# Encoder layer on eight cores: row-pair transposes one unit later, value and weight loads at other steps

## The edit

Five things are changed. In the gated stage PE transposes a pair at `pair_at(job, un, 2)` instead of 1 and DVE evicts it at 3 instead of 2; units of group 0 with i = 2 or 3 wait for the evictions of their own rows. In attention, SP loads the next values at other steps. Pool loads w1 to w3 of the first job only after rows 6, 9 and 11 are normalised; and it loads the key/query weights of head pairs 2 and 3 and both halves of the output weights (w = 8 to 11) only after step 5 of head pair 0, 1, 2 and 3.

```diff
--- before.py
+++ after.py
@@ -525,8 +525,6 @@
                         load_gain(job + 1)
                         for i in range(1, 3):
                             load_x(job + 1, tiles[i], i)
-                    if 0 < hp < 4 and n == 0:
-                        load_far_mid(job, hp, 1)
                     for bt in range(3):
                         for to in range(1, 4):
                             if N == NSTEP * (to - 1) + fill_plan(job, to - 1)[1][bt] + TURN + 2:
@@ -534,11 +532,13 @@
                     for bt in range(3):
                         if hp < 3 and n == fill_plan(job, hp)[1][bt] + 1:
                             rope_gather(job, hp + 1, bt)
-                    if hp < 3 and n == 9:
+                    if 0 < hp < 4 and n == 4:
+                        load_far_mid(job, hp, 1)
+                    if hp < 3 and n == 6:
                         load_near_last(job, hp + 1)
-                    if hp < 3 and n == 16:
+                    if hp < 3 and n == 11:
                         load_far_mid(job, hp + 1, 0)
-                    if hp < 3 and n == 20:
+                    if hp < 3 and n == 22:
                         load_near_first(job, hp + 1)
                 for i in range(3, min(EARLY + 3, len(tiles))):
                     load_x(job + 1, tiles[i], i)
@@ -591,7 +591,9 @@
             e.dma_start(out=cb[:], in_=cmatd[:, :]).then_inc(sem["ld_cb"], 16)
             m.put("ld_cb", "cb", 16)
             blank_rows(0)
-            for w in range(4):
+            load_w(0, 0)
+            for w in range(1, 4):
+                e.wait_ge(sem["dve_norm"], m.at("dve_norm", ("hb", 0, (6, 9, 11)[w - 1])))
                 load_w(0, w)
             k = 0
             for job in range(NJOB):
@@ -631,9 +633,11 @@
                 e.wait_ge(sem["pe_proj"], m.at("pe_proj", ("g", job, 15)))
                 load_w(job, 7)
                 e.wait_ge(sem["pe_proj"], m.at("pe_proj", ("kq", job, 0, len(kq_chunks(job)) - 1)))
+                e.wait_ge(sem["pe_pv"], m.at("pe_pv", (job, 0, 5, 1)))
                 load_w(job, 8)
                 for hp in range(3):
                     e.wait_ge(sem["pe_proj"], m.at("pe_proj", ("kq", job, hp + 1, len(kq_chunks(job)) - 1)))
+                    e.wait_ge(sem["pe_pv"], m.at("pe_pv", (job, hp + 1, 5, 1)))
                     load_w(job, 9 + hp)
                 if job + 1 < NJOB:
                     blank_rows(job + 1)
@@ -934,6 +938,8 @@
                         e.wait_ge(sem[ld], m.at(ld, (job, g)))
                     if un >= 2:
                         e.wait_ge(sem["dve_c1"], m.at("dve_c1", (job, un - 2)))
+                    if g == 0 and i in (2, 3):
+                        e.wait_ge(sem["dve_hT"], m.at("dve_hT", (job, len(first_tiles(job)) + 4 * i - 5)))
                     if i < 4:
                         def cols(kc):
                             return hT[:, kc, i, Q0:Q0 + QL]
@@ -949,7 +955,7 @@
                         project(a, wa, 0, cols)
                         project(b, wb, 0, cols).then_inc(sem["pe_c1"], 1)
                         m.put("pe_c1", ("ab", job, un))
-                    n = pair_at(job, un, 1)
+                    n = pair_at(job, un, 2)
                     if n is not None:
                         for j in range(n, n + 2):
                             transpose_rows(job, j)
@@ -1358,7 +1364,7 @@
                         ins = e.tensor_tensor(out=halo(uTs[g]), in0=a[:, 0:2], in1=b[:, 0:2], op=ALU.mult)
                     ins.then_inc(sem["dve_c1"], 1)
                     m.put("dve_c1", (job, un))
-                    n = pair_at(job, un, 2)
+                    n = pair_at(job, un, 3)
                     if n is not None:
                         for j in range(n, n + 2):
                             evict_rows(job, j)
```

## The program it belongs to

```python
def encoder_layer(x, ...):
    h = rms_norm(x, norm_pre)
    z = h @ w_in                                   # 1024 -> 3584
    q, k, v, g_attn, c_a, c_b, g_conv = split(z)   # 8 heads x 64
    q, k = rope_partial(q), rope_partial(k)        # first 16 of 64 dims
    attn = dilated_mixture_attention(q, k, v) * silu(g_attn)
           # patterns (window, dilation): (128,1), (512,4), (2048,16)
    conv = conformer_conv(c_a, c_b, ...) * silu(g_conv)
           # GLU, depthwise conv width 31, layer norm, swish, pointwise
    y = concatenate([attn, conv]) @ w_out
    return x + rms_norm(y, norm_post)
# x_prompt (8, 4096, 1024) and x_sample (1, 16384, 1024), f32
```

## The kernel as it stood

| what | value |
|---|---|
| time, median of 3 runs | 1800.09 us (1795.46 to 1800.84) |
| the profiled execution's own time | 1792.65 us |
| its span, slowest core (core 3) | 1791.1 us |
| spans of the eight cores | 1757.2 to 1791.1 us |
| PE busy | 1471.4 us, 82% |
| DVE busy | 987.6 us, 55% |
| ACT busy | 905.5 us, 51% |
| chain that ended last | PE 53%, DVE 15%, DMA 11%, ACT 7%, issue 7% |
| mean granted TensorE clock, core 3 | 0.916 |

### One profiled run, no edit

How to read it: one execution, slowest core, us unless ns; L and a number is a source line. 1 busy time by engine, 2 the same in 40 slices (tenths; PEclk the granted TensorE clock), 3 DMA queues, 4 the chain that set the end, 5 groups by cost and what they waited for, 6 DMA issues and landing times.

```text
span 1791.1 us, 33454 instructions; the slowest of 8 cores (1757.2 to 1791.1 us)
## 1 busy us (share of the span) xinstructions
PE 1471.4 (82%) x12048; PEld 766.5 (43%) x12048; DVE 987.6 (55%) x1333; ACT 905.5 (51%) x1438; POOL 104.8 (6%) x149
## 2 busy tenths in 40 slices
PE   1678999888878756998988987884789999898898
PEld 0334434355555323443435556432334344454553
DVE  3666342366677836634237667683664520576766
ACT  3453452376586425255236658552554523466664
POOL 1000131000000000013000000000000310000000
PEclk9989999898969978999989986897899999899989
DMA  9331724343576762173524466767325225255537
GB/s 206 99 98 31 141 76 110 58 95 85 114 210 208 227 127 84 36 136 80 124 41 109 89 134 195 219 219 135 99 77 107 63 71 122 41 116 113 127 119 271
DMA packets 213088, 215.37 MB, mean 120 GB/s; under 512 B 100288, under 2 KB 186304, under 8 KB 212160
## 3 DMA queue, kind: packets, MB, share of 16 engines
q1 hardware_dynamic: 174144, 173.61, 33.5%
q0 software_dynamic: 37488, 34.91, 13.7%
q10 hardware_dynamic: 1296, 4.72, 0.9%
HBM read 188.22 MB, written 44.04 MB: 130 GB/s over the span
## 4 chain that ended last, share of the span: by engine, by line
PE 53%; DVE 15%; DMA 11%; ACT 7%; issue 7%; SPq 4%; POOL 1%; POOLq 1%; DVEq 0%; ACTq 0%
PE psall L670 28%; PE psall L705 5%; PE psall L744 4%; DMA y<-s_AR 4%; DMA s_AR<-s_AR 4%; SPq L450 3%; PE psall L729 2%; PE psall L690 2%; DVE s_AR L1447 2%; DVE s_AR L1218 2%; PE psall L664 2%; DMA s_AR<-xw 2%; ACT s_AR L1037 2%; POOL s_AR L621 1%; PE psall L885 1%
## 5 line engine op out<-in xcount | busy, mean ns | idle before, releaser
L670 PE MATMUL psall<-s_hT,s_wblk 128*128 128x512 bf16 (+1 forms) x2320 | 529.2, 378 | 10.1 <-DVE s_CH L1352 10.1
L1182 ACT ACTIVATE s_AR<-psall 128x1024 bf16<-128x1024 f32 (+1 forms) x288 | 272.5, 952 | 157.0 <-PE psall L818 83.1
L670 PEld LDWEIGHTS psall<-s_hT,s_wblk 128*128 128x128 bf16 x2320 | 207.8, 100 | 251.4 <-issue 35.6
L1410 DVE TENSOR_TENSOR s_AR<-s_AR,s_cb 128x1024 bf16<-128x1024 bf16 (+1 forms) x288 | 182.2, 644 | 89.4 <-ACT s_AR L1182 87.5
L664 PE MATMUL psall<-s_cb,s_AR 128*128 128x128 bf16 x640 | 63.7, 261 | 125.3 <-DVE s_AR L1218 113.4
L744 PE MATMUL psall<-s_wblk,s_hT 128*128 128x512 bf16 x640 | 152.8, 388 | 0.0
L1218 DVE SCALAR_TENSOR_TENSOR s_AR<-s_AR,s_small 128x1024 bf16<-128x1024 f32 x80 | 100.9, 1283 | 80.6 <-ACT s_small L1029 40.7
L670 PE MATMUL psall<-s_hT,s_AR 128*128 128x512 bf16 (+1 forms) x432 | 98.0, 387 | 50.7 <-POOLq L565 49.4
L1295 DVE CAST s_AR<-psall 128x512 bf16<-128x512 f32 x48 | 33.2, 691 | 149.1 <-PE psall L670 148.2
L664 PEld LDWEIGHTS psall<-s_cb,s_AR 128*128 128x128 bf16 x640 | 50.4, 117 | 141.4 <-issue 139.9
L690 PE MATMUL psall<-s_wblk,s_catA 128*128 128x512 bf16 x384 | 101.1, 387 | 10.1 <-DVE s_AR L1447 10.1
(11 more groups left out here) (113 smaller groups left out, 2209.2 us busy)
## 6 DMA issues: line engine op xcount, KB each, us to landing
s_AR<-xw SPq DMA_DIRECT2D x119, 512.0 KB, 4.7
y<-s_AR SPq DMA_DIRECT2D x48, 512.0 KB, 3.9
s_AR<-vscr SPq DMA_DIRECT2D x60, 384.0 KB, 5.5
vscr<-s_AR SPq DMA_DIRECT2D x96, 192.0 KB, 2.2
s_AR<-vscr SPq DMA_DIRECT2D x24, 480.0 KB, 7.0
s_AR<-s_AR SPq DMA_DIRECT2D x192, 32.5 KB, 2.2
s_catA<-wpw POOLq DMA_DIRECT2D x12, 512.0 KB, 11.3
s_wblk<-wkq POOLq DMA_DIRECT2D x12, 512.0 KB, 6.9
```

Source lines behind the costliest of these rows:

```text
L670: ins = e.matmul(ps, lhsT=w[:, kc, c0:c0 + 128], rhs=cols(kc), start=(kc == 0), stop=(kc == 7))
L1182: e.activation(out=P[N % 3][:, 0:2 * w].rearrange("p (h n) -> p h n", h=2), in_=PSALL[:, b0:b0 + 1024].rearrange("p (h n) -> p h n", h=2)[ ...
L1410: e.tensor_tensor(out=pt, in0=pt, in1=mask.unsqueeze(1).to_broadcast([128, n, w]), op=ALU.mult).then_inc(sem["dve_mask"], 1)
```

## Timing with the edit

The kernel now needs 3.8% less time.

The changed kernel takes 1729.19 us (median), the kernel before on the same chip 1797.78 us: ratio 0.962, 95% interval 0.958 to 0.966, 69 us faster. The range of the prediction, 1735 to 1782 us, does not hold it. The profiled execution took 1730.61 us. One of the changed kernel's four executions, at 1804.54 us, was slow, with the cores of one die at a lower granted clock: the two medians here take in every execution (without that one 1727.78 us), while the ratios and every other median leave such slow ones out.

The account below looks back on a forecast made before the run. The prediction took PE to be held up by rows that reach it late. Its terms, 30 + 4 + 10 + 3 = 47 us, of which it kept 42, gave 1758 us, range 1735 to 1782.

Parts of the forecast that it names:

- Gated stage, idle time: Gated stages: PE's waits for normalised pairs shrink by about 10 of each 15 to 19 us, 30 us over three jobs.
- The part held back for squares that wait for the later transposes: Gated stage: ACT's squares wait for the previous pair's later transposes, delaying sigmoids, so not all 15 to 19 us return.
- Gated stage, clock: Gated stages: PE's granted clock rises a little because there are fewer gaps, counted as 4 us.
- Start: Before the first unit: with three weight loads behind rows, first row about 8 us sooner, the next 3; some 10 us.
- Attention: Attention: first scores wait less for rotary rows as weights stop competing; with moved value loads, 3 us of 24.6 us.
- The strongest way to a slower end: Gated stage squares delay sigmoids and products some 1 us a pair, attention's late values stall PE; 1815 us, slower 0.03.

## Afterwards

### Why the prediction was right in direction and too small

The prediction said 1758 us (1735 to 1782) as a sum of four terms, 47 us, of which it kept 42. The kernel got 69 us faster: 1797.78 to 1729.19 us. Three of the four terms failed: the clock and attention were put far too small, and the start had the wrong sign. A fifth, the distance of the slowest core from the median one, was put at nothing. That the four terms came to 52 us on the median core (33.5 + 15.3 - 8.4 + 12), near the predicted 47, is luck: 18 us too much at the start stood against 11 us too little for the clock and 9 us too little for attention. The main cause is the gated stage: with the transposes one unit later and nothing else the kernel took 1742.0 us, and the three gated stages fell from 363.5 to 314.7 us on the median core.

**Gated stage, idle time: right.** The step was that one unit more covers squares, inverse root and normalisation, for about 30 us over three jobs. PE's idle time in the gated stages fell from 60.7 to 27.2 us, 33.5 us. The part held back for squares that wait for the later transposes is there as well, but PE meets it at another place than the prediction said. Its wait for products hardly changed (3.4 us before, 3.2 us after in core 3's second job); the transposes wait 6.4 us for evictions there, longest 4.8 us, where they waited 15.5 us for normalised pairs. In one such wait of the first job the squares stood ahead of the sigmoid, the sigmoid ahead of VectorE's product and the product ahead of the eviction.

**Gated stage, clock: mechanism right, size wrong.** The prediction gave the clock 4 us; it was 15 us. PE's busy time in the same work fell from 302.1 to 286.8 us, and the same fall came with the transposes moved alone (286.8 us), so it needs none of the moved loads. The trace of the kernel before had the price: after a gap PE worked through 4 us at a granted clock of 0.50 with 11 matmuls, against 21 in 4 us at 1.00. PE's work at the half clock fell from 48.5 to 20.2 us over the three stages, and half of that difference, 14 us, is nearly the whole term.

**Start: wrong sign.** The step was that rows land sooner when three weight blocks stand behind them, for 10 us. It cost 8 us: the first unit started at 75.7 us and not 67.3 us. Two things were wrong. First, the blocks were no obstacle to the rows: on the median core the first row was transposed at 20.4 us and not 20.0 us and the last at 65.5 us and not 65.1 us, although the DMA engines' share in core 3's start fell from 0.82 to 0.73. What the first rows share the DMA engines with stayed: the first weight block, which is still issued at once, took 15.5 us to land and 16.0 us before. And PE's longest wait between two rows, behind the rotary tables' work, stayed at 11.15 us (11.14 us before). Secondly, the third moved load is issued just as the last row is done, and Pool must drain at the barrier ahead of the first unit; that drain lasts until the load has landed (on core 3 its last part is issued at 67.30 us and takes 7.4 us, the drain ends at 75.0 us, the first unit starts at 75.35 us). The prediction placed these loads by the units that use them and left the barrier out. With that one block issued behind the barrier the first unit started at 68.4 us and the kernel took 1722.63 us; with all four issued at once again 67.6 us and 1721.5 us.

**Attention: much too small, and for the wrong reason.** The prediction gave 3 us, for first scores that would wait less for rotary rows. That wait stayed at 24.6 us. What did shrink was elsewhere: at the starts of later head pairs VectorE's near-key copy waited for the scatter of rotary rows (24.4 us in six waits on core 3 before, none after), and PE with it (19.2 us in six waits). Attention got 12 us shorter on the median core, and 18 us shorter against the changed kernel with these moves undone (598.7 to 581.0 us; 1748.73 us in all). Two kernels that ran beside each other and differ only by these moves, both with the transposes one unit later and the first weights loaded at once, give the same: 600.2 to 582.5 us of attention, 1742.0 to 1721.5 us in all. Holding the weight loads until step 5 of a head pair does it: with those loads at their old places attention took 592.5 us, with the value loads at their old steps 576.8 us. With both moves undone the first job's output weights were issued at 431.75 us and the scatter at 434.24 us on core 3, and the scatter took 11.7 to 12.2 us to land; with the weights held back no scatter took more than 4.7 us there, whether the value loads stood at their new steps or their old ones. The Trainium skill says, "DMA: Bandwidth & Descriptors", section "Issuing engines are not separate DMA queues", that transfers started from different engines run on the same 16 DMA engines and interleave. The rows agree. A queue of one's own for the weights is no protection. With only the weights at their old places it was the gather, the other half of the exchange, that came late: VectorE's rotations waited 22.0 us for gathers on the median core and not 7.3 us.

**The slowest core: put at nothing.** The metric follows the slowest core, and the prediction spoke of the median kind only. In the profiled executions core 3 was 17 us above the median of the cores before, with the longest attention (605.5 us, the cores' range 581.5 to 605.5) and 24.4 us of copy waits, where core 0 had 5.4 us; after, the slowest was 6 us above it. Over nine further executions of the kernel before the distance was 8.2 to 19.7 us, over the three of the changed kernel 5.6 to 7.7 us. It was 6.9 to 17.9 us with the later transposes alone, and 4.4 to 11.8 us with the moves in attention added to them. That the collisions fell unequally on the cores fits this, but the ranges overlap, so these some 10 us are not shown to be theirs alone.

**The strongest way to a slower end** (squares and sigmoids delayed by more than the covered wait, late values in attention) did not occur: idle time in the gated stages more than halved, and PE waited for no value load. The new value steps may still have cost a little: without them attention was 4 us shorter, and the rotations waited 2.9 us for gathers and not 7.3 us.

Left open: whether that difference of 4 us between two profiled executions is real, why the waits for Pool's drain ahead of the second and third job grew from 49.4 to 52.7 us on core 3, and how the start would go with the first weight block held back too, which was not tried.

### What to carry to other kernels

Price a gap in PE's work twice: the wait itself, and the work behind it at the half clock; here the second was nearly half of the first (15 us beside 33.5 us). Before a load is held back, look for the next barrier on the engine that issues it, because its drain takes in the landing: put it well ahead or behind the barrier. And where small exchanges between partitions sit on the path of every round, keep bulk loads of all queues out of their few microseconds, not only those of the same queue.

### What the hardware showed beyond expectation

- Pool's drain waited for its own DMAs: PE stood 9.06 us with the last block issued 0.3 us after the last row's transposes began, 1.53 us with it issued behind the barrier. In three kernels the drain ended within 0.4 us of the landing of Pool's last DMA. The waits of 24.4 and 25.0 us ahead of the later jobs in the kernel before have the same releaser; they were not tried.
- A scatter of rotary rows that lands in 2 to 5 us took up to 12.2 us when a weight load from another queue and the near values were issued just ahead of it, and at another such place SP took 5.57 us to issue its four parts and not 2.79 us. With the same value loads and the weights held back it landed within 4.6 us.
- After a wait PE worked 4 us at half the granted clock though busy throughout: 11 matmuls fell in them and not 21. Over the three gated stages this made 48.5 us of work at the half clock.
